# Order of expert-weight loads, of the first item's chunks, of gather and transposes, and of the last load in a mixture-of-experts block

### What does this kernel compute?

```python
# SEQ 256 tokens, D_MODEL 1024, 32 experts, top 4, D_FF 1024, all float32
def swiglu_clamped(u):
    u_glu = jnp.minimum(u[..., ::2], SWIGLU_LIMIT)
    u_lin = jnp.clip(u[..., 1::2], -SWIGLU_LIMIT, SWIGLU_LIMIT)
    return u_glu * jax.nn.sigmoid(SWIGLU_ALPHA * u_glu) * (u_lin + 1.0)

# moe_ffn: router, top 4, softmax; tokens sorted by expert; then per expert
    def expert_block(args):
        xblk, e = args
        u = xblk @ w1[e] + b1[e]          # 1024 x 2048 weights
        return swiglu_clamped(u) @ w2[e] + b2[e]   # 1024 x 1024 weights
...
# reference
        h = rms_norm(x, norm_mix[l]) * (1.0 + scale_m) + shift_m
        proj = h @ w_in[l]
        ...
        merged = (jax.nn.sigmoid(g_gdn) * (o_gdn @ w_branch_gdn[l])
                  + jax.nn.sigmoid(g_lru) * (o_lru @ w_branch_lru[l]))
        x = x + gate_m * (merged @ w_out[l])
        h = rms_norm(x, norm_ffn[l]) * (1.0 + scale_f) + shift_f
        x = x + gate_f * moe_ffn(h, w_router[l], b_router[l], w1[l], b1[l], w2[l], b2[l])
    return rms_norm(x, norm_final)
```

### What does the change do?

- SyncE loads the two landing pairs of expert 1 right after chunks 0 to 5 of expert 0; the wait for the normed tokens (h2_ready) that the second of them needs now stands ahead of chunks 6 to 11. The wait for the item table and a register load move ahead of expert 1's chunks 4 to 7.
- Item 0's first layer takes its chunks in the order 4, 5, 6, 7, 0, 1, 2, 3; the gather for item 1 and its transposes are issued inside it.
- In the loop the gather goes behind the second layer and into bank 5, and the activation's transposes follow it, one turn earlier than before.
- The final load of chunks 10 and 11 is cut in two, each half with its semaphore, and TensorE waits for each by itself.
- GpSimd copies a landing pair in four parts of 1024 columns, with one signal at the end.

```diff
--- before.py
+++ after.py
@@ -316,7 +316,7 @@
         c_bc = view(small, 352, (KD, 32))
 
         bank = [ctx.enter_context(nc.psum_tensor(f"bank{i}", [P, BANK], F32)) for i in range(8)]
-        bU, bHS, bAT, bY, bO, bSG = (0, 1), 2, 3, 4, (4, 5, 6, 7), 7
+        bU, bHS, bAT, bY, bO, bSG, bG = (0, 1), 2, 3, 4, (4, 5, 6, 7), 7, 5
 
 
         full = [sem(f"bank_full{i}") for i in range(8)]
@@ -324,6 +324,7 @@
         pre_loaded = [sem(f"pre_loaded{i}") for i in range(HALF)]
         pre_used = sem("pre_used")
         w_loaded = [sem(f"w_loaded{i}") for i in range(SLOTS // 2)]
+        tail_loaded = [sem(f"tail_loaded{i}") for i in range(2)]
         w_landed = [sem(f"w_landed{i}") for i in range(LANDING // 2)]
         w_ready = [sem(f"w_ready{i}") for i in range(SLOTS // 2)]
         w_used = [sem(f"w_used{i}") for i in range(SLOTS // 2)]
@@ -472,14 +473,15 @@
             for c in range(0, SLOTS, 2):
                 first_free(c)
                 load_pair(0, c, weights(c, 2), w_loaded[c // 2])
-            load_pair(1, 0, landing[0], w_landed[0])
-            sp.wait_ge(S["h2_ready"], 2 * TT)
-            load_pair(1, 2, landing[1], w_landed[1])
+                if c == 4:
+                    load_pair(1, 0, landing[0], w_landed[0])
+                    sp.wait_ge(S["h2_ready"], 2 * TT)
+                    load_pair(1, 2, landing[1], w_landed[1])
+            wait_evac(sp, "table")
+            n_runs = sp.value_load(run_count, min_val=E, max_val=ITEMS - 1)
             for c in range(LANDING, KD, 2):
                 sp.wait_ge(w_used[c // 2], 1)
                 load_pair(1, c, weights(c, 2), w_loaded[c // 2])
-            wait_evac(sp, "table")
-            n_runs = sp.value_load(run_count, min_val=E, max_val=ITEMS - 1)
             with sp.Fori(STATIC, n_runs) as m:
                 now = sp.value_load(run_expert[0:1, ds(m, 1)], min_val=0, max_val=E - 1)
                 before = sp.value_load(run_expert[0:1, ds(m - 1, 1)], min_val=0, max_val=E - 1)
@@ -493,8 +495,18 @@
 
                     load_first(now, begun_at, before_at + 1)
                     load_second(before, before_at)
-            load_second(sp.value_load(run_expert[0:1, ds(n_runs - 1, 1)], min_val=0, max_val=E - 1),
-                        sp.value_load(run_first[0:1, ds(n_runs - 1, 1)], min_val=1, max_val=ITEMS - 1))
+            final = sp.value_load(run_expert[0:1, ds(n_runs - 1, 1)], min_val=0, max_val=E - 1)
+            final_at = sp.value_load(run_first[0:1, ds(n_runs - 1, 1)], min_val=1, max_val=ITEMS - 1)
+            sp.wait_ge(w_used[4], final_at)
+            load_pair(final, KD, weights(KD, 2), w_loaded[4])
+            sp.wait_ge(w_used[5], final_at)
+            rows = w2[0, ds(final, 1), 4 * P:8 * P, :].rearrange("a (p k) n -> p (a k n)", k=4)
+            for part in range(2):
+                s = slice(2048 * part, 2048 * part + 2048)
+                sp.dma_start(weights(10, 2)[:, s], rows[:, s]).then_inc(tail_loaded[part], 16)
+            for part in range(2):
+                sp.wait_ge(tail_loaded[part], 16)
+            sp.sem_inc(w_loaded[5], 16)
             for t in range(TT):
                 for half in range(2):
                     s = slice(512 * half, 512 * half + 512)
@@ -860,9 +872,9 @@
             open_bank(pe, "keys")
             ended(pe.matmul(bank_of("keys")[0:E, 0:E], ones[0:E, 0:E], key_diag, start=True, stop=True), "keys")
 
-            def layer1(i, between):
-
-                for k in range(KD):
+            def layer1(i, between, order=range(KD)):
+
+                for n, k in enumerate(order):
                     if k % 2 == 0:
                         pe.wait_ge(w_ready[k // 2], i + 1)
                     w = weights(k)
@@ -871,18 +883,18 @@
                             at = 1024 * group + 512 * half
                             mm = pe.matmul(bank[bU[half]][64 * group:64 * group + 64, :],
                                            hsel[:, k % 4, C64 * (k // 4):C64 * (k // 4) + C64],
-                                           w[:, at:at + 512], start=k == 0, stop=k == KD - 1)
+                                           w[:, at:at + 512], start=n == 0, stop=n == KD - 1)
                     if k % 2:
                         mm.then_inc(w_used[k // 2], 1)
-                    between(k)
-
-            def tables(k):
-
-                if k == 0:
+                    between(n)
+
+            def tables(n):
+
+                if n == 0:
                     wait_evac(pe, "keys")
                     open_bank(pe, "end")
                     ended(pe.matmul(bank_of("end")[0:E, 0:2], before, counts, start=True, stop=True), "end")
-                if k == 1:
+                if n == 1:
                     pe.wait_ge(S["item_ready"], 1)
                     open_bank(pe, "table")
                     pe.matmul(bank_of("table")[0:1, 0:ITEMS], cst[0:E, C_INDEX:C_INDEX + 1], one_hot, start=True, stop=True)
@@ -899,7 +911,7 @@
                     for t in range(TT):
                         mm = pe.transpose(bank_of("gateT")[0:E, P * t:P * t + P], G[:, t, :], ident)
                     ended(mm, "gateT")
-                if k == 3:
+                if n == 3:
                     wait_evac(pe, "posT")
                     open_bank(pe, "pick")
                     for t in range(TT):
@@ -912,11 +924,17 @@
                         mm = pe.matmul(bank_of("gpick")[:, ITEMS * t:ITEMS * t + ITEMS], sgT[0:E, P * t:P * t + P], one_hot,
                                        start=True, stop=True)
                     ended(mm, "gpick")
+                if n == 5:
+                    pe.wait_ge(S["sel_ready"], 2)
+                    gather(bAT).then_inc(S["gathered"], 1)
+                if n == 6:
+                    pe.wait_ge(S["hn_ready"], 1)
+                    turn(bHS, hn_cols).then_inc(S["hsel_turned"], 1)
 
             for b in bU:
                 pe.wait_ge(evac[b], sum(1 for v in plan.values() if v[0] == b))
             pe.wait_ge(S["hsel_ready"], 1)
-            layer1(0, tables)
+            layer1(0, tables, (4, 5, 6, 7, 0, 1, 2, 3))
             for b in (bHS, bAT, *bO):
                 pe.wait_ge(evac[b], sum(1 for v in plan.values() if v[0] == b))
 
@@ -943,11 +961,13 @@
                     mm = pe.transpose(bank[b][:, P * t:P * t + P], sg[:, t, :], ident)
                 mm.then_inc(S["sg_turned"], 1)
 
-            def layer2(i, b):
+            def layer2(i, b, final=False):
 
                 pe.wait_ge(S["actT_ready"], i + 1)
                 for c in range(KD, SLOTS):
-                    if c % 2 == 0:
+                    if final and c >= 10:
+                        pe.wait_ge(tail_loaded[c - 10], 16)
+                    elif c % 2 == 0:
                         pe.wait_ge(w_ready[c // 2], i + 1)
                     w = weights(c).rearrange("p (k n) -> p k n", k=2)
                     for kk in range(2):
@@ -959,26 +979,23 @@
                     if c % 2:
                         mm.then_inc(w_used[c // 2], 1)
 
-            pe.wait_ge(S["sel_ready"], 2)
-            gather(bAT).then_inc(S["gathered"], 1)
             pe.wait_ge(S["y_ready"], 1)
             pe.wait_ge(S["sgT_ready"], 1)
             pe.wait_ge(S["x_added"], 1)
             scatter("scattered")
-            pe.wait_ge(S["hn_ready"], 1)
-            turn(bHS, hn_cols).then_inc(S["hsel_turned"], 1)
+            turn_activation(0)
             wait_evac(pe, "table")
             last = pe.value_load(pass_end, min_val=E - 1, max_val=ITEMS - 2)
             with pe.Fori(0, last) as i:
                 pe.wait_ge(S["hsel_ready"], i + 2)
                 pe.wait_ge(S["u_read"], i + 1)
-                layer1(i + 1, lambda k: turn_activation(i) if k == 1 else None)
-                pe.wait_ge(S["sel_ready"], i + 3)
-                pe.wait_ge(S["actT_ready"], i + 1)
-                gather(bAT).then_inc(S["gathered"], 1)
+                layer1(i + 1, lambda k: None)
                 pe.wait_ge(S["x_added"], i + 2)
                 turn_gates(i, bSG)
                 layer2(i, bY)
+                pe.wait_ge(S["sel_ready"], i + 3)
+                gather(bG).then_inc(S["gathered"], 1)
+                turn_activation(i + 1)
                 pe.wait_ge(S["hn_ready"], i + 2)
                 turn(bHS, hn_cols).then_inc(S["hsel_turned"], 1)
                 pe.wait_ge(S["y_ready"], i + 2)
@@ -986,8 +1003,7 @@
                 scatter("scattered")
             pe.wait_ge(S["hsel_ready"], last + 2)
             turn_gates(last, bHS)
-            turn_activation(last)
-            layer2(last, bU[0])
+            layer2(last, bU[0], True)
             pe.wait_ge(S["y_ready"], last + 2)
             pe.wait_ge(S["sgT_ready"], last + 2)
             scatter("tail_scattered")
@@ -1445,9 +1461,9 @@
                         ins = v.tensor_tensor(xs, xs, bank[bO[2 * t + half]][:, :], ALU.add)
                 ins.then_inc(S["x_added"], 1)
 
-            def activate(i):
-
```

(27 more changed lines are left out.)

### What did one profiled run look like?

The page is one execution under the profiler, slowest core; times in us unless marked ns, Lnnn a source line. Parts: engine busy times, 40 slices in busy tenths (PEclk is TensorE's granted clock), DMA queues, the critical chain, the costliest instruction groups (busy, mean ns, idle before and its releaser), DMA issues.

```text
span 1264.3 us, 16286 instructions
## 1 busy us (share of the span) xinstructions
PE 1200.9 (95%) x5783; PEld 553.4 (44%) x5783; DVE 554.6 (44%) x916; ACT 171.1 (14%) x314; POOL 286.9 (23%) x99
## 2 busy tenths in 40 slices
PE   5999999998999999999999999989999999999996
PEld 2888889855333333333333333333333333333332
DVE  0574775345645424252454344343424345434233
ACT  1212521112111000010011001100000011010002
POOL 0001631000422222222242222222222412222220
PEclk9999999999999999999999999999999999999999
DMA  9944557798799999999998999999998899999994
GB/s 347 314 140 133 211 223 256 224 298 333 316 424 430 429 427 430 428 428 429 385 422 355 429 427 430 428 428 430 428 428 363 361 430 429 429 428 429 429 428 191
DMA packets 63688, 465.29 MB, mean 368 GB/s; under 512 B 7505, under 2 KB 32178, under 8 KB 36018
## 3 DMA queue, kind: packets, MB, share of 16 engines
q1 hardware_dynamic: 58448, 460.24, 88.6%
q10 hardware_dynamic: 5090, 4.49, 1.7%
q0 software_dynamic: 128, 0.26, 0.1%
HBM read 462.09 MB, written 1.05 MB: 366 GB/s over the span
## 4 chain that ended last, share of the span: by engine, by line
PE 62%; DMA 26%; DVE 4%; POOL 3%; issue 1%; SPq 1%; ACT 1%; POOLq 0%; DVEq 0%; ACTq 0%
DMA ring<-in_w 24%; PE bank L872 24%; PE bank L551 11%; PE bank L956 10%; POOL ring L1850 3%; PE bank L573 3%; PE bank L930 3%; PE bank L839 3%; PE bank L741 2%; PE bank L772 2%; DMA ring<-in_w_ada 1%; PE bank L846 1%; DVE gatesT L1470 1%; DVE gatesT L1457 1%; DVE gatesT L1465 1%
## 5 line engine op out<-in xcount | busy, mean ns | idle before, releaser
L872 PE MATMUL bank<-ring,gatesT 128*64 128x512 f32 x2176 | 489.1, 602 | 26.0 <-POOL ring L1850 24.2
L1850 POOL COPY ring<-ring 128x4096 f32 x66 | 240.0, 3639 | 774.9 <-DMA ring<-in_w 623.7
L872 PEld LDWEIGHTS bank<-ring,gatesT 128*64 128x64 f32 x2176 | 155.2, 138 | 328.4 <-issue 320.2
L956 PE MATMUL bank<-ring,gatesT 128*64 128x512 f32 x1088 | 241.2, 595 | 2.2 <-POOLq L1838 2.2
L1453 DVE TENSOR_TENSOR ybT<-bank,modreg 128x512 f32<-128x512 f32 x68 | 43.8, 686 | 355.1 <-PE bank L872 355.0
L551 PE MATMUL bank<-hT,ring 128*128 128x256 f32 x640 | 140.9, 380 | 0.0
L956 PEld LDWEIGHTS bank<-ring,gatesT 128*64 128x64 f32 x1088 | 75.1, 137 | 144.0 <-issue 135.6
L551 PEld LDWEIGHTS bank<-hT,ring 128*128 128x128 f32 x640 | 120.4, 190 | 17.0 <-issue 1.3
L1445 DVE TENSOR_TENSOR x_sb<-x_sb,bank 128x512 f32<-128x512 f32 x136 | 84.2, 679 | 35.1 <-PE bank L930 34.7
L1470 DVE TENSOR_TENSOR gatesT<-bank,modreg 128x512 f32<-128x512 f32 x34 | 23.5, 690 | 156.1 <-PE bank L956 156.1
L930 PE MATMUL bank<-gatesT 64*128 64x512 f32 x280 | 69.6, 615 | 6.4 <-DVE gatesT L1470 2.9
(11 more groups left out here) (297 smaller groups left out, 751.2 us busy)
## 6 DMA issues: line engine op xcount, KB each, us to landing
ring<-in_w SPq DMA_DIRECT2D x192, 2048.0 KB, 19.3
ring<-in_w_ada SPq DMA_DIRECT2D x24, 1024.0 KB, 8.9
ring<-in_w_in SPq DMA_DIRECT2D x20, 1024.0 KB, 5.2
ring<-in_w_out SPq DMA_DIRECT2D x4, 1024.0 KB, 12.0
ring<-in_w_branch_gdn SPq DMA_DIRECT2D x4, 512.0 KB, 5.8
ring<-in_w_branch_lru SPq DMA_DIRECT2D x4, 512.0 KB, 6.8
ring<-modreg ACTq DMA_DIRECT2D x24, 64.0 KB, 6.4
x_sb<-in_x SPq DMA_DIRECT2D x2, 512.0 KB, 5.6
```

The source lines that it names most:

```text
L872: mm = pe.matmul(bank[bU[half]][64 * group:64 * group + 64, :], hsel[:, k % 4, C64 * (k // 4):C64 * (k // 4) + C64], w[:, at:at + 512], st ...
L956: mm = pe.matmul(bank[b][64 * group:64 * group + 64, :], actT[:, k % 4, 64 * (k // 4):64 * (k // 4) + 64], w[:, kk, 512 * group:512 * grou ...
L1850: g.tensor_copy(weights(2 * n, 2), ring_pairs[:, ds(src, 1), :].rearrange("p a n -> p (a n)"))\
```

### What were the times without the change?

| what | value |
|---|---|
| median of 3 runs (lowest to highest) | 1267.05 us (1266.06 to 1268.24) |
| the profiled execution: time, span | 1266.11 us, 1264.3 us |
| TensorE busy, granted clock | 1200.9 us (95%), 0.991 |
| VectorE, ScalarE, GpSimd busy | 554.6, 171.1, 286.9 us |
| moved by DMA | 465.29 MB, mean 368 GB/s |
| first layer, busy and TensorE idle before it | 489.1 us, 26.0 us |
| one GpSimd copy of a landing pair, 66 of them | 3.64 us |
| from the first bias addition to the activation's end, an undisturbed item (452.94 to 456.47 us) | 3.5 us |
| one turn of the loop where TensorE sets the pace (435.44 to 462.04 us) | 26.6 us |

### What was predicted before the run?

The prediction took the kernel to be bound by the weight stream from about 350 us on. Its terms, 1267.05 - 3.2 (end) + 2.0 (start), gave 1265.8 us; it stated 1265.6 us, range 1261.5 to 1269.5.

### Did it help?

New time over old: 1.0026, so close to no change.

The changed kernel took 1270.12 us (median of 10 runs, 1268.97 to 1271.50), the kernel before 1267.05 us beside it (10 runs, 1264.51 to 1269.90). The ratio is 1.0026 with a 95% interval from 1.0017 to 1.0034: slower by 3 us. The profiled execution of the changed kernel took 1270.5 us, span 1268.7 us; that of before had a span of 1264.3 us, so the two traces are 4.4 us apart, 1.3 us more than the medians.

A forecast was written before the change was run, and what follows sets the result against it.

The forecast's parts named there:

- The weight stream bounds the middle: From about 350 us on: DMA moves 428 GB/s without a gap, so time can be won only where the stream stands still.
- The load of landing pairs earlier is worth nothing: At the start: expert 1's loads come forward, but the full ring holds the next load; the earlier gap was about 1 us.
- The start costs 1 to 3 us, say 2: Item 1's first layer, behind item 0's transposed activation, starts at about 334 us instead of 330.80: a loss of 2 us.
- the collision's price: At the start: item 0's activation waits some 2 us for the GpSimd copy of 3.6 us that begins at the same moment.
- The end gains 3.5 us: Last loads: gather behind the second layer releases two 1.72 us earlier, halving the last wins 1.8; copies cost perhaps 0.3.
- Nothing happens around the experts with two items: Around the two experts with a second pass: no change expected, 0 us in the sum.
- The strongest way to the other side: Activation and four-part copy hinder each other: item 1 5 us late, chain copies lose 1.5 us, 1270.4 us; slower overall 0.17.

### Why was the prediction wrong?

The forecast was 1265.6 us, in a range of 1261.5 to 1269.5: a start later by 2 us, an end shorter by 3.2 us, nothing in the middle (these terms add up to 1265.85 us). The measured time is 1270.12 us against 1267.05 us. Three terms were mis-sized, each in the same direction: the start cost 4.7 us and not 2, the end gave 1.1 us and not 3.2, and the experts with two items cost 0.9 us and not nothing. These are lengths of time in which the weight stream stood still, read from one trace of each kernel; they add up to 4.5 us, where the two traces are 4.4 us apart and the medians 3.1 us.

The main cause of the slower kernel is the start of the experts. Item 0's first layer in the order 4 to 7, 0 to 3 signals chunks 2 and 3 only at its end, so GpSimd's copy of the next expert's pair into them begins together with item 0's activation on VectorE, and the change also puts that activation's transposes ahead of item 1's first layer. The activation takes 5.9 us instead of 3.5, TensorE stands for 4.05 us, then runs at 1.2 GHz for some 3 us and loses 1.5 us more, and the weight stream, whose ring is full, waits for it: from 340 to 350 us it carries 23 and then 69 GB/s where it carried 390 before. With the order alone put back the kernel took 1267.58 us, with the copy alone held behind the activation 1267.67 us: each is 2.5 us under the changed kernel.

The second cause is the gather behind the second layer: with the gather alone put back in front the kernel took 1268.45 us, 1.7 us under the changed kernel (by the ratios to the kernel before run beside them, 1.0026 for the changed kernel, 1.0006 here and 1.0007 and 1.0006 in the two cases above, it is worth as much as the collision). With order and gather both put back it took 1265.29 us, 0.14% under the kernel before. So the two losses together, 4.8 us, outweigh what the rest of the change gains.

The collision is about half of what the start lost. With the order put back the stream still stood for 20.8 us there, against 23.0 in the changed kernel and 18.3 before: item 1's first layer stands behind the transposed activation, starts at 332.62 us instead of 330.80, and ran into the slow clock. No run put these transposes back into the layer, so this half is read from the traces and not shown by a run.

Point by point:

- **The weight stream bounds the middle, and time is won or lost only where it stands.** This held: 428 to 429 GB/s between the standstills in every kernel, and the sum of the differences in standstill, 4.5 us, is within its rounding the difference of the two spans, 4.4 us.
- **The load of landing pairs earlier is worth nothing, as the ring is full soon after.** The traces bear this out, though no run put the loads back by themselves. The stream ran nearly without a gap from 300 to 330 us and then stood for longer; the loads that came earlier only met the full ring earlier. The next load behind it, chunks 4 and 5 of expert 2, was issued at 347.51 us against 342.32 us before.
- **The start costs 1 to 3 us, say 2.** This is the step that failed most: it cost 4.7 us. The mechanism was named, and the collision's price too (2 us forecast; 5.9 - 3.5 = 2.4 us measured). Item 1's first layer was to start near 334 us and started at 335.40 us: item 0's first layer ended 0.5 us later than forecast, the collision took 0.4 us more, and 0.6 us lie between the transposes and the layer, in which the trace shows no wait. What was left out altogether is what TensorE pays after standing. The granted clock was 0.50 from 336 to 338 us, and the 64 matmuls of item 1's first layer took 15.38 us against 13.88 us a turn later. This agrees with the Trainium skill, "TensorE: Matmul & The Clock Gate", on the clock gate, in that the clock is 1.2 GHz after TensorE has stood and comes back under load.
- **The end gains 3.5 us, 1.7 by the gather and 1.8 by the halved load, less 0.3.** It gained 1.1 us. The forecast cut two pieces from a chain that ended in a load, and took it that the load would still be last. It was not: behind the last wait for a full load, at 1241.42 us, TensorE has 16.2 us of work of its own, to 1257.65 us, and the halves land in time without being waited for. With the last pair in one transfer the last second layer still ran with 0.02 us between its parts, and the standstill of the last window was 16.5 us against 16.4. The gather's new place does free the slots earlier, but it also puts the gather itself between the last full load and the last second layer; with the gather in front, the standstill of the last window is 17.1 us against 16.4, and 16.5 us against 16.3 where the old order was put back as well. So each piece is worth under 1 us where the other is there.
- **Nothing happens around the experts with two items.** They cost 0.9 us more (+1.1 and -0.2 us). The loop's second layer now waits about 1 us for its last pair wherever the stream sets the pace, 15.5 us in all where it was 2.2 us. Just ahead of such an expert a gather in front would cover 0.95 us of that wait, and the one behind does not. With the gather in front the two windows took 0.8 and 0.9 us less and the kernel 1268.45 us; with the old order too, 1265.29 us.
- **The strongest way to the other side, 1270.4 us, by copy and activation hindering each other at each of the four parts.** The number was near by luck: it had item 1 start 5 us late (4.6 us measured), but also 1.5 us lost by the cut copies and the full 3.2 us gained at the end, and neither came. With each copy as one instruction the activation took the same 5.9 us and the kernel 1271.23 us. Here it matters when a copy starts, and not how it is cut. The Trainium skill, "SBUF — State Buffer", on who interferes with whom, says that GpSimd and VectorE share one pair of ports, that a VectorE instruction needs it when it has two SBUF inputs or runs in a two-port mode, and that in such a mode whoever comes first has the pair for the whole instruction. The trace agrees: beside the whole copy one operation takes 2.78 us instead of 0.43, and the additions that read a PSUM bank are not touched, 1.29 us for both with a copy beside them and without.

Not settled: why the clock fell after a stand of 1.72 us in the kernels with the order put back and with the copy held (15.30 and 15.37 us for item 1's first layer) and not in the one with order and gather both put back (13.95 us, the same stand). Nor is it settled what the slow clock costs in the end: of these kernels, the one with the order put back sent its next load at 344.66 us and the one with both put back at 343.56 us, but from 200 to 400 us their streams ran at 317 and 318 GB/s, a difference in standstill of 0.5 us that is within the rounding. The 1.5 us are those of one layer in one profiled execution.

### What carries over to other kernels?

Where a transfer bounds the kernel, keep a ledger of its standstill, window by window: it says in which stage a change was paid for, which a total can't. Before using one signal for more than it was made for, look at what else it starts, as two engines that hinder each other may then begin together. Before moving work out from ahead of a wait, look at how long that wait is: what stood inside it was free. And before cutting pieces from the chain that ends last, lay out what stands behind the piece before it: the second chain may be hardly shorter, and takes over. Here two cuts of 1.7 and 1.8 us gave 1.1 us together.

### What did the hardware show that was not expected?

- After a stand of TensorE of 1.72 us, four transposes and a further 0.6 us, the granted clock fell to 1.2 GHz in two of three profiled kernels, at a price of 1.4 to 1.5 us for the layer; it fell in all four profiled kernels that stood for 4.04 to 4.07 us, where the same first layer took 14.89, 15.38, 16.31 and 16.33 us against 13.88 us.
- Four copies of 1024 columns beside VectorE's operations take 4.38 us, against 3.60 us for the one copy of 4096 columns; VectorE's activation takes 5.9 us in both cases. Cutting the copy spread the wait over three operations and did not shorten their sum. Over the whole kernel VectorE is busy for 530.4 us with the copies cut and for 561.8 us with them whole.
